# Streaming the query units ahead of the last four tiles of u, and turning u's own rows after the keys and values

## The chip, the cores and the metric

The kernel runs on all 8 cores of one Trainium2 chip, the same program on each. A core computes its own 64 tokens of the 512; nothing is exchanged between cores. The metric is the device time in microseconds of the slowest core, lower is better.

## The reference

The reference is one encoder block in float32 (D = 2048, 512 tokens). Cut to what matters here:

```python
h = rms_norm(x, norm1_g)
proj = h @ w_in                      # u (1024) | q (1024) | k (128) | v (128) | two gates (2 x 2048)
y_a = s5_mixer(u, ...)               # state space scan over all 512 tokens, then GLU
y_b = sink_window_attention(q, k, v) # window of 128 keys
merged = sigmoid(gate_a) * (y_a @ w_a) + sigmoid(gate_b) * (y_b @ w_b)
x = x + merged @ w_o
h2 = rms_norm(x, norm2_g)
x = x + (silu(h2 @ w_gate) * (h2 @ w_up)) @ w_down
return rms_norm(x, normf_g)
```

u is needed by every core for all tokens before its own, since the scan starts at token 0. All the other projections are needed for the core's 64 tokens alone (keys and values for 64 more).

## The kernel before, in words

**Weights.** Every weight but that of u is streamed in units of 128 x 2048 float32 (1 MB). A ring in SBUF has 16 places at the start (the list `PLACES`; some are lent away or come later), and SyncE issues one transfer per unit in the order of `UNITS`. Unit n goes into the place whose last unit is the oldest, and its issue waits on the semaphore `units_done` until that last unit is used up (`load`, line 389 issues). Units 0 to 7 are q's (`ring<-w_q`), 8 and 9 the keys' and values' (`ring<-w_k`), 10 to 41 the gates' (`ring<-w_g`). Unit 16 goes where unit 0 was, unit 18 where unit 2 was, and so on: units 16 and 17 wait for q's first pair of units, 18 and 19 for its second, 20 to 23 for the third and fourth, 24 and 25 for the keys and values. From unit 54 on (`CLOSE`, w_a) a transfer is also held until the third one before it has landed (line 387).

**TensorE.** u is computed over all 512 tokens in 8 tiles of 128 tokens x 512 columns (`TILES`; one PSUM bank each, `u_bank`), in 16 steps over k. Each tile and step takes three matmuls (line 982: high and low parts of x and w). In the last step, k = 15, the three matmuls of one tile stand together. Behind the fourth tile stand q's first pair of units (`stream("q0", 0, 1)`, 16 matmul instructions in the trace, line 1003) and the sums of squares (lines 1044 to 1048, `ssq_done`), and then the last four tiles. After u, TensorE walks the hand-written list `ORDER`: the rest of q, `u_turn` (the 64 own rows of u are transposed into the bank side0, line 1103), `kv` (lines 1091 and 1093), `tab0` (tables of powers for the scan, line 1139), then the gates' units between further pieces of the scan (`past0` and so on).

**The other engines.** ScalarE copies the u tiles out of PSUM (lines 514, 524, 528; semaphore `u_out`), scaled by the roots that VectorE makes from the sums of squares, copies the turned rows (`u_turned`, line 551), the tables (`v_t`, line 576) and q's block (`g_sb`, line 545). VectorE makes the keys and values (lines 755, 756) and later does the scan. GpSimd duplicates the keys (`k_dup`, line 445) and spreads the powers. Bank side0 is taken by `u_turn` only when ScalarE has copied six tiles out (`take(0, ...)`, `u_out` 6), side1 and side2 by `tab0` after the seventh and the eighth.

Of the kernel before, what the change touches and what calls it, by code (L numbers as in the profile page):

```python
# [53 lines left out]
def chain(jobs):  # L54

    out = [jobs[0]]
    for a, b in zip(jobs, jobs[1:]):
        n = DEPTH_OF[b[0]] // UK
        out += [f"{b}:0-1", f"turn {a}", f"{b}:1-{n}"]
    return out  # L60
# [2 lines left out]
DEPTH_OF = {"q": KT, "g": KT, "b": HT, "l": HT, "a": HT, "o": KT, "F": KT, "d": FT}  # L63
FFN = DFF // NB

ORDER = ["q0:0-1", "q0:1-4", "u_turn", "kv", "tab0", "g0:0-1", "turn q0", "past0", "tab1", "g0:1-2", "past1", "tab2", "g0:2-3", "past2", "tab3",
# [6 lines left out]
ORDER += ["turn l0"] + chain(["a0", "a1"]) + ["turn a1"] + chain(["o0", "o1"]) + ["turn o1"]  # L73
_ff = chain([f"F{n}" for n in range(FFN)])
ORDER += [_ff[0], "norm2"] + _ff[1:4] + ["resid"] + _ff[4:] + [f"turn F{FFN - 1}"] + ["d0:0-11", "d1:0-1", "turn d0", "d1:1-4", "squares",
                                                                     "d1:4-11", "ends", "out"]


UNITS, INDEX, BLOCK, BEGUN = [], {}, {}, {}
for _step in ORDER:  # L80
    _job, _, _part = _step.partition(":")
# [87 lines left out]
def build(nc, x_t, weights, lam_p, b_p, c_p, vecs_p, sinks_p, ident_p, bias_p, u_s, out_t):  # L169
    with ExitStack() as ctx:  # L170
# [15 lines left out]
        for g, (_, n, x_kb, w_kb) in enumerate(GROUPS):  # L186
            x_raw.append(at(f"x_raw{g}", [P, n, T], x_kb))
            x_low.append(at(f"x_low{g}", [P, n, T], x_kb, F32R))
            w_raw.append(at(f"w_raw{g}", [P, HT, n * P], w_kb))
            w_low.append(at(f"w_low{g}", [P, HT, n * P], w_kb, F32R))  # L190
# [70 lines left out]
        def banks(name, n):  # L261
            return [ctx.enter_context(nc.psum_tensor(f"{name}{i}", [P, NB], F32)) for i in range(n)]

        acc, turn, side = banks("acc", 2), banks("turn", 2), banks("side", 4)
# [42 lines left out]
        def arrived(u):  # L307

            return raw_here[PLACE[u]], 16 * (NTH[u] + 1)
# [8 lines left out]
        def k_tiles(tile, width):  # L318
            return tile[:, :].rearrange("p (k n) -> p k n", n=width)
# [39 lines left out]
        def _(sp):  # L359
# [37 lines left out]
            for g, (k0, n, _, _) in enumerate(GROUPS):  # L397
                if k0 >= 12:

                    sp.wait_ge(k_done, k0 - 10)  # L400
                sp.dma_start(x_raw[g][:, :, TOK:], x_t[:, k0:k0 + n, 0:T - TOK]).then_inc(x_here[g], 16)
                sp.dma_start(x_raw[g][:, :, 0:TOK], x_t[:, k0:k0 + n, T - TOK:]).then_inc(x_here[g], 16)
                w_k = weights["u"][:, :, P * k0:P * (k0 + n)].rearrange("c p n -> p c n")
                if g == 0:
                    sp.dma_start(w_raw[g][:, 0:4, :], w_k[:, 0:4, :]).then_inc(w_here[g], 16)
                    sp.dma_start(w_raw[g][:, 4:8, :], w_k[:, 4:8, :]).then_inc(w_here0, 16)
                else:
                    sp.dma_start(w_raw[g][:, :, :], w_k).then_inc(w_here[g], 16)
                if g == 2:
                    sp.dma_start(bb[:, 0:2, :, :], b_p).then_inc(b_here, 16)  # L410
# [10 lines left out]
        def _(pool):  # L421
# [18 lines left out]

            for step in ORDER:
                if step == "kv":
# [29 lines left out]
        def _(act):  # L472
# [73 lines left out]

            for step in ORDER:
                kind, _, rest = step.partition(" ")
# [104 lines left out]
        def _(dve):  # L653
# [94 lines left out]

            for step in ORDER:
                kind, _, rest = step.partition(" ")  # L750
# [210 lines left out]
        def _(pe):  # L961
# [4 lines left out]
            def take(bank, sem_, value):  # L966

                pe.wait_ge(*free[bank])
                free[bank] = (sem_, value)
                return side[bank]  # L970
# [6 lines left out]
            def u_part(i, k, hi_x, hi_w, start=False, stop=False):  # L977

                j, n = TILES[i]
                x = (xk_hi[k % 2][:, :] if hi_x else x_of(x_low, k))[:, P * j:P * j + P]  # L980
                w = wk_hi[k % 2][:, NB * n:NB * n + NB] if hi_w else w_of(w_low, k)[:, 4 * n:4 * n + 4, :]
                return mm(u_bank[i][:, :], x, w, start=start, stop=stop)  # L982

            def stream(job, i0, i1):

                nb, kt = BLOCK[job], DEPTH_OF[job[0]]
                if i0 == 0:
                    pe.wait_ge(*fed[job[0]])
                    if nb >= 2:
                        pe.wait_ge(g_ready, nb - 1)  # L990
                    else:
                        pe.wait_ge(u_out, 2 + nb)
                for i in range(i0, i1):
                    us = [INDEX[job, i, e] for e in range(2)]
                    for u in us:
                        pe.wait_ge(*arrived(u))
                    for j in range(UK):
                        k = UK * i + j
                        for e, u in enumerate(us):
                            if us[1] == len(UNITS) - 1 and j == UK // 2:  # L1000
                                pe.wait_ge(last_here[e], 16)
                            rows = slice(64 * e, 64 * e + 64)
                            ins = mm(acc[nb % 2][rows, :], still[job[0]][:, k, :], k_tiles(ring[PLACE[u]], NB)[:, j, :],  # L1003
                                     start=k == 0, stop=k == kt - 1)
                    ins.then_inc(units_done, 2)
# [5 lines left out]
            for k in range(KT):  # L1011
                pe.wait_ge(xhi_ready, k + 1)
                pe.wait_ge(whi_ready, k + (2 if k else 1))
                if k < KT - 1:
                    for i in range(len(TILES)):
                        if k == 0 and i == 4:
                            pe.wait_ge(whi_ready, 2)
                        u_part(i, k, True, True, start=k == 0)
                    pe.wait_ge(wlo_ready, k + 1)
                    for i in range(len(TILES)):  # L1020
                        u_part(i, k, True, False)
                    pe.wait_ge(xlo_ready, k + 1)
                    for i in range(len(TILES)):
                        ins = u_part(i, k, False, True)
                    ins.then_inc(k_done, 1)
                else:

                    for i in range(len(TILES)):
                        u_part(i, k, True, True)
                        pe.wait_ge(wlo_ready, k + 1)  # L1030
                        u_part(i, k, True, False)
                        pe.wait_ge(xlo_ready, k + 1)
                        u_part(i, k, False, True, stop=True).then_inc(tile_done, 1)
                        if i == 3:

                            pe.wait_ge(xg_ready, KT)
                            stream("q0", 0, 1)
                            pe.wait_ge(ones_ready, 1)
                            pe.wait_ge(sqk_added, KT - 1)
                            out_ = take(3, var_ready, 1)  # L1040
                            own_sq, prev_sq = sq_all[:, 0:TOK], sq_all[:, T - TOK:]
                            for e, part in enumerate((prev_sq, own_sq)):
                                rows = slice(64 * e, 64 * e + 64)
                                mm(out_[:, rows], ones[:, :], part, start=True, stop=True)
                                mm(out_[rows, P + 4:P + 5], part, ones[:, 0:1], start=True, stop=True)
                                mm(out_[rows, P + 5:P + 6], own_sq, ones[:, 0:1], start=True, stop=True)
                            for j in range(QT):
                                ins = mm(out_[:, P + j:P + j + 1], sq_all[:, P * j:P * j + P], ones[:, 0:1],
                                         start=True, stop=True)
                            ins.then_inc(ssq_done, 1)  # L1050

            def add_squares(n):

                if n == 0:
                    take(2, var_ready, 2)
                pe.wait_ge(sq_ready, n + 1)
                for h in range(2):
                    k0 = 8 * n + 4 * h
                    ins = mm(side[2][:, 0:4 * TOK], ones[:, :], sq[:, k0:k0 + 4, :].rearrange("p k t -> p (k t)"),
                             start=k0 == 0, stop=k0 == 12)  # L1060
                return ins
# [256 lines left out]
```

## Time and profile before

| | us |
|---|---|
| three runs: median (lowest to highest) | 740.82 (728.38 to 757.17) |
| the profiled execution, its own time | 724.75 |
| span of its slowest core (core 5) | 722.9 |
| spans of all cores | 719.7 to 722.9 |
| TensorE busy | 596.9 (83%) |
| VectorE busy | 200.6 (28%) |
| ScalarE busy | 107.6 (15%) |
| moved by DMA | 236.63 MB, mean 327 GB/s |

All rows quoted below come from that one profiled execution; the times in them are microseconds from the start of the core's span. The time of the execution is 1.85 us more than the span of its slowest core. The DMA share of a stretch is the mean busy share of the core's 16 DMA engines; 1.00 means that there was always work for all of them.

### The profile page before, as it was taken

How to read it: one execution, taken by the hardware profiler on the slowest of the kernel's cores; microseconds unless marked ns; L12 is line 12 of the kernel's file. 1: busy time of each engine (PE TensorE's matmuls, PEld its weight loads, DVE VectorE, ACT ScalarE, POOL GpSimd, SP SyncE). 2: the span in 40 equal slices, each digit the busy share in tenths (PEclk: the TensorE clock that was granted, in tenths of full speed). 3: DMA queues.
4: the chain of work that ended last, by engine and by line, in shares of the span. 5: the costliest groups of instructions: out<-in, count | busy, mean ns of one | idle time of the engine just before them, and what ended most of it. 6: DMA issues, size and time to landing. Idle time of an engine off the chain costs nothing.

```text
span 722.9 us, 7485 instructions; the slowest of 8 cores (719.7 to 722.9 us)
## 1 busy us (share of the span) xinstructions
PE 596.9 (83%) x3029; PEld 271.2 (38%) x3029; DVE 200.6 (28%) x421; ACT 107.6 (15%) x196; POOL 22.6 (3%) x35
## 2 busy tenths in 40 slices
PE   9999999999969378999997788766776767677675
PEld 7888856544434122333242222222222222222221
DVE  4997510499999711010100000000000000000002
ACT  5544441143121010010110000000000000001000
POOL 0000002023010000000000000000000000000000
PEclk9999999999989789888788778998889899989999
DMA  7999999999999999999999999999999999999994
GB/s 220 289 294 347 342 310 329 341 341 342 342 327 301 328 325 338 343 343 340 342 341 340 336 342 341 347 334 339 335 345 347 335 345 336 346 334 345 336 343 143
DMA packets 44753, 236.63 MB, mean 327 GB/s; under 512 B 6416, under 2 KB 15760, under 8 KB 17968
## 3 DMA queue, kind: packets, MB, share of 16 engines
q1 hardware_dynamic: 43648, 233.85, 96.1%
q10 hardware_dynamic: 864, 1.72, 0.8%
q0 software_dynamic: 208, 0.59, 0.4%
q8 instruction: 24, 0.39, 0.3%
q14 instruction: 9, 0.07, 0.0%
HBM read 235.56 MB, written 0.52 MB: 327 GB/s over the span
## 4 chain that ended last, share of the span: by engine, by line
DMA 48%; PE 36%; DVE 13%; issue 1%; SPq 1%; ACT 1%; DVEq 0%; ACTq 0%
PE acc L1003 20%; DMA ring<-w_d 19%; DMA ring<-w_U 13%; DMA ring<-w_G 13%; PE side L982 5%; DVE tmp L148 3%; PE turn L982 3%; PE acc L982 3%; DVE own L149 2%; DMA w_raw<-w_u 2%; DVE own L151 2%; DMA bias<-bias_p 2%; PE turn L1235 1%; DVE power L337 1%; DVE b_tmp L338 1%
## 5 line engine op out<-in xcount | busy, mean ns | idle before, releaser
L1003 PE MATMUL acc<-ring,xg 128*64 128x512 f32 x1024 | 269.7, 678 | 49.6 <-DMA ring<-w_U 49.1
L1003 PEld LDWEIGHTS acc<-ring,xg 128*64 128x64 f32 x1024 | 84.0, 153 | 214.2 <-issue 213.2
L1003 PE MATMUL acc<-ring,m_t 128*64 128x512 f32 x352 | 92.0, 669 | 38.9 <-DMA ring<-w_d 37.4
L951 DVE SCALAR_TENSOR_TENSOR s_c<-s_b,turn 128x256 f32<-128x256 f32 x11 | 4.6, 421 | 230.4 <-ACT s_b L642 230.4
L1003 PEld LDWEIGHTS acc<-ring,m_t 128*64 128x64 f32 x352 | 30.9, 151 | 97.9 <-issue 96.2
L1003 PE MATMUL acc<-ring,mrg 128*64 128x512 f32 x128 | 33.1, 683 | 1.5 <-DVE mrg L941 1.5
L545 ACT ACTIVATE g_sb<-acc,col 128x512 f32<-128x512 f32 x11 | 7.6, 689 | 154.6 <-PE acc L1003 152.9
L697 DVE TENSOR_TENSOR w_low<-w_raw,wk_hi 128x1024 fp32r<-128x1024 f32 x16 | 19.6, 1225 | 19.0 <-ACT wk_hi L495 16.3
L982 PE MATMUL side<-wk_hi,xk_hi 128*128 128x512 f32 x64 | 20.3, 393 | 0.2 <-ACT wk_hi L495 0.2
L982 PE MATMUL side<-w_low,xk_hi 128*128 128x512 f32 x64 | 20.1, 391 | 0.1
L982 PE MATMUL side<-wk_hi,x_low 128*128 128x512 f32 x64 | 20.0, 389 | 0.0
L1235 PEld LDWEIGHTS turn<-ident,g_sb 128*128 128x128 f32 x96 | 10.4, 144 | 23.9 <-issue 17.3
L917 DVE SCALAR_TENSOR_TENSOR g_sb<-acc,resid 128x512 f32<-128x512 f32 x1 | 0.7, 692 | 65.5 <-PE acc L1003 65.5
L1235 PE MATMUL turn<-ident,g_sb 128*128 128x128 f32 x96 | 16.4, 296 | 2.9 <-ACT g_sb L545 2.9
L1003 PEld LDWEIGHTS acc<-ring,mrg 128*64 128x64 f32 x128 | 10.1, 153 | 22.8 <-issue 21.0
L1003 PE MATMUL acc<-ring,ya 128*64 128x512 f32 x64 | 15.9, 654 | 2.2 <-DVE ya L933 2.2
L896 DVE SCALAR_TENSOR_TENSOR g_sb<-acc,resid 128x256 f32<-128x256 f32 x2 | 0.8, 418 | 58.8 <-PE acc L1003 58.8
L487 ACT ACTIVATE xk_hi<-x_raw,vecs 128x512 fp32r<-128x512 f32 x16 | 11.6, 724 | 35.3 <-PE side L982 35.2
L495 ACT ACTIVATE wk_hi<-w_raw 128x1024 fp32r<-128x1024 f32 x15 | 15.8, 1050 | 4.3 <-DMA w_raw<-w_u 4.3
L1003 PE MATMUL acc<-ring,yb 128*64 128x512 f32 x64 | 14.4, 597 | 0.7 <-ACT yb L599 0.7
L148 DVE TENSOR_TENSOR tmp<-tmp,a_dup 128x512 f32<-128x512 f32 (+1 forms) x30 | 14.2, 473 | 0.9
L149 DVE TENSOR_TENSOR own<-own,tmp 128x256 f32<-128x256 f32 x30 | 13.7, 456 | 1.0
(225 smaller groups left out, 533.6 us busy)
## 6 DMA issues: line engine op xcount, KB each, us to landing
ring<-w_G SPq DMA_DIRECT2D x44, 1024.0 KB, 9.1
ring<-w_U SPq DMA_DIRECT2D x44, 1024.0 KB, 9.2
ring<-w_d SPq DMA_DIRECT2D x42, 1024.0 KB, 9.3
ring<-w_g SPq DMA_DIRECT2D x32, 1024.0 KB, 13.7
ring<-w_o SPq DMA_DIRECT2D x16, 1024.0 KB, 9.2
ring<-w_q SPq DMA_DIRECT2D x8, 1024.0 KB, 19.5
ring<-w_b SPq DMA_DIRECT2D x8, 1024.0 KB, 16.7
ring<-w_a SPq DMA_DIRECT2D x8, 1024.0 KB, 9.1
```

The costliest lines, as they stand in the source:

```text
L148: mine(v.tensor_tensor(t, prev.unsqueeze(2).to_broadcast(shape), a.unsqueeze(1).to_broadcast(shape), ALU.mult))
L149: mine(v.tensor_tensor(into, cur, t[:, :, 0], ALU.add))
L151: return v.tensor_tensor(by_part, by_part, t[:, :, 1].rearrange("p n (r g) -> p n r g", r=2)[:, :, ::-1, :], ALU.add)
L337: mine.count(v.tensor_tensor(power[:, gs, :, new], power[:, gs, :, old], a_re, ALU.mult))
L338: mine(v.tensor_tensor(t, power[:, gs, :, old], a_im, ALU.mult))
L487: run(xk_hi[k % 2][:, :], x_of(x_raw, k), ACT.Copy, scale=vecs[:, k:k + 1]).then_inc(xhi_ready, 1)
L495: run(w_hi, w_of(w_raw, k), ACT.Copy).then_inc(whi_ready, 1)
L545: run(g_sb[nb % 2][:, :], acc[nb % 2][:, :], ACT.Copy, scale=scale).then_inc(g_ready, 1)
L697: v.tensor_tensor(w_of(w_low, k), w_of(w_raw, k), wk_hi[k % 2][:, :].bitcast(F32).rearrange("p (c n) -> p c n", n=P), ALU.subtract).then_i ...
L982: return mm(u_bank[i][:, :], x, w, start=start, stop=stop)
L1003: ins = mm(acc[nb % 2][rows, :], still[job[0]][:, k, :], k_tiles(ring[PLACE[u]], NB)[:, j, :], start=k == 0, stop=k == kt - 1)
L1235: ins = flip(turned_into[:, i], g_sb[nb % 2][:, P * i:P * i + P], ident[:, :])
```

## The change

Two edits, both on the order in which TensorE gets its work. Inside k = 15, behind the sums of squares, the other three pairs of q's units are streamed too, so that they stand ahead of the last four tiles of u. And in `ORDER`, `u_turn` moves behind `kv`. No matmul is added or taken away, and the order of the units, and so the order of the transfers on SyncE, is the same.

```diff
-ORDER = ["q0:0-1", "q0:1-4", "u_turn", "kv", "tab0", "g0:0-1", "turn q0", ...
+ORDER = ["q0:0-4", "kv", "u_turn", "tab0", "g0:0-1", "turn q0", ...
...
                                 ins = mm(out_[:, P + j:P + j + 1], sq_all[:, P * j:P * j + P], ones[:, 0:1],
                                          start=True, stop=True)
                             ins.then_inc(ssq_done, 1)
+                            stream("q0", 1, 4)
```

TensorE, inside k = 15, behind the sums of squares: before, the 12 matmuls of the last four tiles stand there (`turn` and `side` are the banks of those tiles), and the second pair of q's units (ring_51, ring_52) behind them.

```order
208 L1048 MATMUL side<-ones,sq_all 128x1 x4
209 L982 MATMUL turn<-wk_hi_104,xk_hi_102 128x512
210 L982 MATMUL turn<-w_low_100,xk_hi_102 128x512
211 L982 MATMUL turn<-wk_hi_104,x_low_98 128x512
...
220 L982 MATMUL side<-wk_hi_104,x_low_98 128x512
221 L1003 MATMUL acc<-ring_51,xg 64x512
222 L1003 MATMUL acc<-ring_52,xg 64x512
```

After the change, the same place of TensorE's program:

```order
208 L1048 MATMUL side<-ones,sq_all 128x1 x4
209 L1003 MATMUL acc<-ring_51,xg 64x512
210 L1003 MATMUL acc<-ring_52,xg 64x512
...
232 L1003 MATMUL acc<-ring_56,xg 64x512
233 L982 MATMUL turn<-wk_hi_104,xk_hi_102 128x512
```

All three pairs (24 rows here) moved up by the 12 rows of the tiles, and the tiles moved down by the 24.

TensorE, from the end of q's units to the first gate unit (ring_57 and ring_58 hold the keys' and values' weights, ring_62 the first gate unit), before:

```order
244 L1003 MATMUL acc<-ring_56,xg 64x512
245 L1103 MATMUL side<-ident,u_own 64x64 x16
246 L1091 MATMUL side<-xg,ring_57 64x128 x32
247 L1093 MATMUL side<-ring_58,xg 64x128 x32
248 L1139 MATMUL side<-ident,power 128x128 x8
249 L1003 MATMUL acc<-ring_62,xg 64x512
```

And after the change:

```order
244 L982 MATMUL side<-wk_hi_104,x_low_98 128x512
245 L1092 MATMUL side<-xg,ring_57 64x128 x32
246 L1094 MATMUL side<-ring_58,xg 64x128 x32
247 L1104 MATMUL side<-ident,u_own 64x64 x16
248 L1140 MATMUL side<-ident,power 128x128 x8
249 L1003 MATMUL acc<-ring_62,xg 64x512
```

The last tile of u now stands directly ahead of the keys and values, and the turn of u's own rows directly ahead of `tab0`. From row 248 on the two programs are the same; the other engines' programs are the same throughout.

## Rows read from the trace of the kernel before

**Rows 1.** The page: the slices' DMA share and rate, and the chain's shares.

```profile
DMA  7999999999999999999999999999999999999994
GB/s 220 289 294 347 342 310 329 341 341 342 342 327 301 328 325 338 343 343 340 342 341 340 336 342 341 347 334 339 335 345 347 335 345 336 346 334 345 336 343 143
DMA 48%; PE 36%; DVE 13%; issue 1%; SPq 1%; ACT 1%; DVEq 0%; ACTq 0%
```

**Rows 2.** The chain that ended last, in order of time: start us, us, what.

```profile
98.42 0.98 PE side L1048 x8
99.41 0.80 PE turn L982 x3
100.21 2.07 PE side L982 x9
102.28 10.45 PE acc L1003 x48
112.73 1.08 PE side L1103 x32
...
142.91 0.95 PE side L1153 x32
143.88 0.69 DVE prods L772
...
255.28 5.35 PE acc L1003 x16
...
379.84 9.52 DMA ring<-w_G
...
704.20 7.57 DMA ring<-w_d
...
711.91 3.67 PE acc L1003 x16
```

**Rows 3.** Stretches of core 5: us, busy of PE, PEld, DVE, ACT, POOL, clock, DMA share, GB/s.

```profile
104.00:106.00 2.00, 2.00 (x12) 0.70 (x10) 0.00 (x0) 1.95 (x5) 0.00 (x0) 1.00 0.85 352
106.00:108.00 2.00, 2.00 (x12) 0.72 (x10) 0.00 (x0) 0.61 (x2) 0.00 (x0) 1.00 0.59 160
108.00:110.00 2.00, 2.00 (x14) 0.59 (x10) 0.00 (x0) 0.00 (x0) 0.00 (x0) 1.00 0.98 414
110.00:112.00 2.00, 2.00 (x12) 0.70 (x10) 0.00 (x0) 0.00 (x0) 0.00 (x0) 1.00 1.09 426
...
120.00:222.00 102.00, 94.57 (x798) 46.04 (x796) 82.37 (x168) 29.30 (x64) 20.03 (x27) 0.97 0.99 337
...
380.00:700.00 320.00, 235.07 (x874) 79.43 (x874) 9.22 (x21) 11.88 (x22) 0.00 (x0) 0.86 1.00 340
```

**Rows 4.** SyncE's issues of units 16 and 17, of 18 and 19, and of 36.

```profile
97.09 0.85 SPq L389 DMA_DIRECT2D ring<-w_g  x2
...
105.90 0.80 SPq L389 DMA_DIRECT2D ring<-w_g  x2
...
160.98 0.80 SPq L389 DMA_DIRECT2D ring<-w_g  x2
```

**Rows 5.** Line 389, issue to landing: units 16 and 17; 18 and 19; 36.

```profile
DMA to landing us min/median/max: 8.9/10.7/12.6
...
DMA to landing us min/median/max: 6.8/8.2/9.6
...
DMA to landing us min/median/max: 9.0/9.0/9.0
```

**Rows 6.** The same stretch on core 4, then core 6; below, core 6's units 36 and 37.

```profile
104.00:108.00 4.00, 4.00 (x22) 1.33 (x20) 0.00 (x0) 1.78 (x3) 0.00 (x0) 1.00 0.29 111
108.00:112.00 4.00, 4.00 (x20) 1.29 (x18) 0.00 (x0) 0.00 (x0) 0.00 (x0) 1.00 0.77 250
...
104.00:108.00 4.00, 4.00 (x20) 1.29 (x18) 0.00 (x0) 2.05 (x4) 0.00 (x0) 1.00 0.34 133
108.00:112.00 4.00, 4.00 (x22) 1.39 (x20) 0.00 (x0) 0.00 (x0) 0.00 (x0) 1.00 0.54 186
...
DMA to landing us min/median/max: 9.7/11.3/12.9
```

**Rows 7.** SyncE's waits from 222 to 380 us: total us, times, longest.

```profile
SPq L387 <- DMA ring<-w_o: 45.5, 16, 4.9
SPq L389 <- PE acc L1003: 0.9, 3, 0.3
```

**Rows 8.** ScalarE in order of time: start us, us, line, what.

```profile
104.76 1.85 ACT L528 ACTIVATE u_past<-side,rs 128x512 f32<-128x512 f32 x3
113.85 0.60 ACT L551 ACTIVATE u_turned<-side 128x512 f32<-128x512 f32 x1 [7.25 <-PE side L1103]
121.63 1.09 ACT L576 ACTIVATE v_t<-side 128x512 f32<-128x512 f32 x2 [7.18 <-PE side L1139]
122.60 0.69 ACT L545 ACTIVATE g_sb<-acc,rs 128x512 f32<-128x512 f32 x1
```

**Rows 9.** TensorE in order of time.

```profile
113.74 3.71 PE L1091 MATMUL side<-xg,ring 128*64 128x128 f32 x64
117.28 3.66 PE L1093 MATMUL side<-ring,xg 128*64 128x128 f32 x64
120.88 1.09 PE L1139 MATMUL side<-ident,power 128*128 128x128 f32 x8
```

**Rows 10.** The cores: span and mean granted clock.

```profile
core 4: 722.6 us, clock 0.908
core 5: 722.9 us, clock 0.896
core 6: 722.6 us, clock 0.879
```

More of the change, by code:

```diff
@@ L64 @@
 FFN = DFF // NB
-ORDER = ["q0:0-1", "q0:1-4", "u_turn", "kv", "tab0", "g0:0-1", "turn q0", "past0", "tab1", "g0:1-2", "past1", "tab2", "g0:2-3", "past2", "tab3",
+ORDER = ["q0:0-4", "kv", "u_turn", "tab0", "g0:0-1", "turn q0", "past0", "tab1", "g0:1-2", "past1", "tab2", "g0:2-3", "past2", "tab3",
          "g0:3-4", "past3", "b_turn", "power1", "g1:0-1", "turn g0", "bu0", "bu1", "g1:1-2", "bu2", "bu3",
```

## Prediction

> **What bounds the kernel now.** I read the page first: its row of DMA shares stands at 9 in nearly every slice and the chain that ended last is DMA for 48% [rows 1]. The chain in order of time then says where which limit holds [rows 2]. Up to 143.9 us it is TensorE; from there to 255 it is mostly VectorE's scan, and then TensorE again, which works off units that have landed. At 379.84 it changes to the transfers and stays with them to the last unit; 3.67 us of matmul and a tail of a few us follow 711.91. In 380 to 700 the DMA share is 1.00 at 340 GB/s [rows 3]. So the end comes when the last byte comes, and what counts is not how long TensorE works but how long the DMA engines stand empty, wherever that is, as long as the lead won there is still there at 380.
>
> The stretches of core 5 show such a hole at one place [rows 3]: the share is 0.85 in 104 to 106 and 0.59 in 106 to 108. From 120 to 222 it is 0.99. The issues tell what the hole is [rows 4, 5]: units 16 and 17 go out at 97.09, when q's first pair is used up, and land by 110.1; the next issue, unit 18, comes only at 105.90, when q's second pair is used up, and it lands 6.8 us later. A unit (1.05 MB) takes 3.1 us at 340 GB/s, so 3.7 us pass between an issue and the first moment at which its data can keep the engines full. 105.90 is 4.1 us ahead of the landing of unit 17, and the engines run partly dry before that landing.
>
> **Edit 1: three pairs of q ahead of the last four tiles.** Nothing is added; 12 matmuls are moved behind 48. They last from 99.41 to 102.28, 2.87 us [rows 2]. So q's second, third and fourth pair are each used up 2.87 us earlier and units 18 to 23 are issued that much earlier: 18 at 103.03, 7.1 us ahead of the landing of 17 where 3.7 are needed. The hole on core 5 then closes. Its size is (0.15 + 0.41) x 2 us = 1.1 us.
>
> What the moved tiles cost: they end at 112.7 in place of 102.2. Four banks stay taken for 10.5 us longer and ScalarE copies them later; the last three copies take 1.85 us together [rows 8]. The tiles end about 0.7 us apart, a copy is 0.6 to 0.7 us, so the last is out by about 114. Who waits for it: `u_turn` (six tiles out) and `tab0` (all eight). Ahead of both now stand the keys and values, 7.2 us of TensorE which need none of those banks [rows 9], so `u_turn` would start at 120 with 6 us to spare. That is what hides the later copies; without edit 2, `u_turn` would stand at 112.7 and wait for about 1 us. q's block copy on ScalarE (`g_sb`, at 122.60 [rows 8]) comes behind the table copies as before and does not move. I cost all this at nothing.
>
> **Edit 2: u_turn behind kv.** 1.08 us of matmul [rows 2] change places with 7.2 us. The keys' and values' places are free 1.1 us earlier, units 24 and 25 are issued that much earlier, and GpSimd's two `k_dup` transfers and the spreading of powers too. The copy of the turned rows on ScalarE moves from 113.85 to about 121, directly ahead of the first table's copies at 121.63, which it ends at about the moment these are wanted; if it held them up, by at most its 0.60 us [rows 8], this would be the ring's time alone, as `past0` has the 3.65 us of a gate pair and q's turn ahead of it. Zero from below, 0.6 from above; I take zero. From `tab0` on TensorE has the same work at the same time, so VectorE's scan starts where it did.
>
> **Does the lead last to 380?** Three places could take it back. (a) Units up to 53 are released by TensorE at unchanged times from unit 26 on, so a lead of the transfers eats into their reserve. The thinnest one I found is unit 36: issued at 160.98, landed 9.0 us later [rows 4, 5]. With the lead of 1.1 us that is 7.9, still over the 6.8 at which unit 18 ran dry. (b) From unit 54 on each issue waits for the landing of the third before it, so the lead is handed on; TensorE's release held SyncE there for 0.9 us in all, in three waits [rows 7]. (c) From 255 to 380 TensorE lags behind the landed units and catches up at 379.84; it will catch up about 1 us later, at no cost.
>
> **Sum.** Core 5: 722.9 - 1.1 = 721.8. Cores 4 and 6 have larger holes [rows 6]: on core 4 (0.71 + 0.23) x 4 = 3.8 us, on core 6 (0.66 + 0.46) x 4 = 4.5 us. There the gain is bounded by the 2.87 us of the move; at unit 36 of core 6, 9.7 - 2.87 = 6.8 is just enough. Both go from 722.6 to about 719.7 [rows 10]. The slowest core stays core 5, at 721.8, and the execution at 724.75 - 1.1 = 723.6. The three runs shown have a median 16 us above the profiled execution and spread over 29 us, far more than the effect; carried over to that median the forecast is 740.82 - 1.1 = 739.7.
>
> **The rivals.**
>
> *The hole is paid back anyway (0.30): no change, 740.8.* Behind the hole core 5 moves 414 and 426 GB/s [rows 3]; the mean of the four rows is (352 + 160 + 414 + 426) / 4 = 338, no less than the 340 of the long stretch. If the memory behind the core, and not its DMA engines, is the limit, a moment's emptiness costs core 5 nothing. Against it: in the same 8 us core 4 is at 111 and 250 GB/s [rows 6], so bytes were lost somewhere.
> The Trainium skill (HBM Reference, Specifications) says that two cores share one HBM domain and that a core streaming alone gets well above its share of about 358 GB/s. By that rule the hole of a core is partly its neighbour's gain, and closing both at once gives back only what the pair as a whole did not move. The trace agrees with the rates above 410 beside a neighbour that was nearly idle; which cores are pairs it does not show.
> Taking 4 and 5 as neighbours, their bytes in 104 to 112 (core 5: 338, core 4: 180 GB/s) are 162 short of 680, or 8 x 162 / 680 = 1.9 us for each; this lies between the other two cases.
>
> *The larger gain (0.15): -2.9 us, 737.9.* If the slowest core is bound by its neighbours' rate, or if it is core 4 or 6 that ends last in another execution, the full 2.87 us count. Against it: core 5 is last here and its own hole is 1.1.
>
> *Slower (0.07).* The one mechanism that I see is the late copying: TensorE stands at `u_turn` or `tab0` until ScalarE has emptied the banks of the last tiles. It has 6 us to spare. Beyond that each us delays `past3` and the whole scan, and with it all releases from unit 26 on; the transfers notice it once unit 36's reserve is gone, that is after another 7.9 - 6.8 = 1.1 us. So it decides from about 7 us of lateness on; with 10 us it would give +2 to 3 us (743 to 744), and to cost 2% it would need over 20. ScalarE has only 1.85 us of such copies behind one another and was idle for 7.25 us after them [rows 8], which is why I give it little.
>
> **How the numbers follow.** The hole closes and the lead is kept: 0.48. Paid back: 0.30. Larger gain: 0.15. Slower: 0.07. All four lie within 3 us of one another, and a change of less than 2% (14.8 us) can't be told from none by a measurement of this kernel. Faster by over 2% would need five times the largest hole: 0.03, for what the measurement does. Slower by over 2%: 0.04, the far end of the late copies and the same share for the measurement. Within 2%: 0.93. The range has to take in the spread of the runs: from 722.0, which is the profiled execution less 2.8, to 756.0, about the highest run less 1.1. The effect itself I expect between -2.9 and +0.6 us.
>
> **What would show each step right or wrong.** In the changed trace unit 18 is issued near 103.0 on core 5 and the shares of 104 to 108 are over 0.95; if they are and the landing of the last unit (711.8) does not come earlier, the hole was paid back. TensorE has no gap between 99 and 143, above all none ahead of lines 1104 and 1140; a gap there would be the slower rival. The copy of the turned rows stands near 121 on ScalarE and the table copies start by 121.7. Units 24 and 25 go out about 1.1 us earlier. Unit 36 is issued at 161 as before and lands in 7 to 8 us; landing in 6.8 or less would say that the lead was cut off there. The prediction would be wrong as a whole if the scan on VectorE started at another time than 143.9, since that would mean that a wait was moved that I have not seen.

## The result, and the profile after the change

| | before | changed | 
|---|---|---|
| median of 20 runs each, us | 731.14 | 739.03 |
| lowest to highest, us | 728.38 to 757.58 | 727.72 to 754.43 |
| ratio, 95% interval | 1 | 1.0067, 1.0036 to 1.0098 |
| the profiled execution, its own time, us | 724.75 | 738.55 |

The changed kernel is slower by 0.7%. The ratio leaves out, on both sides, executions more than 1.5% above the fastest of the same kernel and those in which one half of the chip (cores 0 to 3 or 4 to 7) took over 1% longer at a lower clock, which is why it is smaller than that of the medians, while the counts of pairs of cores further down take in every execution (without the ones left out here 0 to 7% of the pairs of before are long, and 28 and 35% of those of the changed kernel). I had forecast -1.1 us and had put 0.07 on slower.

The cores of the changed kernel's profiled execution, span and mean granted clock:

```profile
core 0: 726.5 us, clock 0.874
core 1: 728.2 us, clock 0.878
core 2: 721.4 us, clock 0.873
core 3: 724.2 us, clock 0.873
core 4: 735.3 us, clock 0.874
core 5: 736.8 us, clock 0.878
core 6: 725.4 us, clock 0.939
core 7: 722.4 us, clock 0.943
```

Two neighbouring cores, 4 and 5, end at 735.3 and 736.8 us, 13 to 14 us above their spans before [rows 10]. Cores 2, 3, 6 and 7 are 1.2 to 2.8 us above theirs, cores 0 and 1 some 6 us (720.8 and 721.5 before). So most of the loss is not in the kernel's work as such, it is something that befell one pair; what cores 0 and 1 lost, no run explains. The stretches of core 5 (columns as in [rows 3]) show what befell it:

```profile
101.00:103.00 2.00, 2.00 (x12) 0.72 (x10) 0.17 (x1) 1.36 (x3) 0.00 (x0) 1.00 1.01 344
103.00:105.00 2.00, 2.00 (x10) 0.66 (x8) 0.00 (x0) 0.00 (x0) 0.00 (x0) 0.81 0.95 328
105.00:107.00 2.00, 2.00 (x10) 0.58 (x8) 0.00 (x0) 0.00 (x0) 0.00 (x0) 0.81 1.04 336
...
120.00:144.00 24.00, 24.00 (x238) 13.83 (x234) 6.21 (x12) 5.03 (x9) 5.77 (x12) 0.81 1.00 319
144.00:200.00 56.00, 56.00 (x400) 25.49 (x397) 44.49 (x99) 17.28 (x31) 10.71 (x14) 0.81 0.85 266
200.00:230.00 30.00, 27.53 (x188) 11.76 (x184) 23.34 (x45) 5.80 (x22) 2.77 (x1) 0.81 1.00 329
```

The column ahead of the DMA share is TensorE's granted clock. At 103 us it falls from 1.00, the level of 2.4 GHz, to 0.81, which is neither of the two levels (0.50 would be 1.2 GHz), and stays at 0.81 in all of these rows. The engine had run without a gap since 10 us: four of u's tiles, q's first pair, the sums, and from 98.5 on q's other three pairs. Core 4 fell at the same time. Before the change, the same stretches of core 5 had a clock of 1.00 up to 200 us:

```profile
144.00:200.00 56.00, 54.85 (x462) 25.39 (x460) 53.12 (x115) 18.09 (x33) 11.20 (x14) 1.00 0.99 342
```

In this stretch TensorE gives the ring's places back. At 0.81 everything on it is stretched, as the chain of core 5 in order of time shows (start us, us, what):

```profile
97.50 0.98 PE side L1048 x8
98.49 11.76 PE acc L1003 x48
110.24 1.00 PE turn L982 x3
111.25 2.36 PE side L982 x9
113.61 4.36 PE side L1092 x64
117.97 4.20 PE side L1094 x64
122.17 1.23 PE side L1104 x32
123.40 1.20 PE side L1140 x8
124.60 4.36 PE acc L1003 x16
...
264.61 2.85 PE side L1200 x54
...
321.59 3.37 PE acc L1003 x15
324.96 8.25 DMA ring<-w_G
```

q's 48 matmuls take 11.76 us where they took 10.45 [rows 2], and one pair of a gate's units 4.36 us where it took 3.58:

```profile
121.97 3.58 PE acc L1003 x16
```

On VectorE the last products of the past (line 772) start at 150.8 in place of 143.9. `tab0` starts at 123.4, 2.5 us later than before [rows 9], and TensorE stays on the chain to 219 us (before, the scan took over at 143.9). The releases come later and later and the DMA engines run dry: 266 in place of 342 GB/s over 144 to 200, which is 56 x 76 / 342 = 12.4 us of transfers. SyncE's issues there have no reserve left; the three between 160 and 175 us land this many us after their issue (unit 36 had 9.0 [rows 5]):

```profile
DMA to landing us min/median/max: 5.4/5.7/9.2
```

From 325 us on the transfers set the end, as before from 380 [rows 2], and what was lost by then stays lost.

What I had predicted of the order itself did happen. SyncE issues units 18 and 19 of core 5 at 102.1 us; I had forecast 103.0, but the sums end 0.9 us earlier in this execution:

```profile
102.11 1.67 SPq L389 DMA_DIRECT2D ring<-w_g  x2
```

and the hole of [rows 3] and [rows 6] is closed. ScalarE copies u's last tiles and the turned rows without a wait of TensorE:

```profile
112.70 1.84 ACT L528 ACTIVATE u_past<-side,rs 128x512 f32<-128x512 f32 x3
123.44 0.60 ACT L551 ACTIVATE u_turned<-side 128x512 f32<-128x512 f32 x1 [8.90 <-PE side L1104]
```

One more thing happens to the clock at this place. On some cores, whether or not their neighbour does the same, it drops to 0.50, the level of 1.2 GHz, right behind the sums, whose matmuls write one or 64 columns, and is back at 1.00 some 3 us later. In the changed kernel this happened on cores 1 and 6, here on core 1:

```profile
98.00:100.00 2.00, 2.00 (x10) 0.90 (x11) 1.24 (x2) 0.32 (x1) 0.00 (x0) 0.64 0.97 352
100.00:102.00 2.00, 2.00 (x7) 0.51 (x6) 0.99 (x4) 1.70 (x3) 0.00 (x0) 0.51 0.98 328
102.00:104.00 2.00, 2.00 (x12) 0.70 (x10) 0.00 (x0) 0.23 (x1) 0.00 (x0) 1.00 0.87 291
```

In the kernel before it happened on cores 4 and 6 (0.57 on average over 99 to 103 us), the two with the larger holes of [rows 6]: their last four tiles took 4.4 us in place of 2.87, and units 18 and 19 went out at 106.7 and 107.0.

### The profile page after: what moved, and what is told of

The parts are those of the page before. It is cut to its first block, busy times and chain, and to the rows that moved or that the text cites. A ratio compares the mean times of both kernels' runs of the same rounds, so it can differ in the third digit from the quotient of the medians.

```text
span 736.8 us, 7485 instructions; the slowest of 8 cores (721.4 to 736.8 us)
## 1 busy us (share of the span) xinstructions
PE 606.9 (82%) x3029; PEld 275.9 (37%) x3029; DVE 200.6 (27%) x421; ACT 108.2 (15%) x196; POOL 21.9 (3%) x35
## 4 chain that ended last, share of the span: by engine, by line
DMA 54%; PE 36%; DVE 7%; issue 1%; ACT 1%; SPq 0%; DVEq 0%
DMA ring<-w_d 19%; DMA ring<-w_U 18%; PE acc L1003 17%; DMA ring<-w_G 17%; PE side L982 6%; PE turn L982 3%; PE acc L982 3%; DVE tmp L148 2%; PE side L1140 1%; PE side L1129 1%; PE side L1154 1%; DVE own L149 1%; DVE own L151 1%; PE turn L1236 1%; DMA w_raw<-w_u 1%
## 5 line engine op out<-in xcount | busy, mean ns | idle before, releaser
L1003 PE MATMUL acc<-ring,xg 128*64 128x512 f32 x1024 | 273.7, 685 | 63.4 <-DMA ring<-w_U 61.7
L1003 PE MATMUL acc<-ring,m_t 128*64 128x512 f32 x352 | 94.5, 687 | 35.7 <-DMA ring<-w_d 34.1
L1003 PE MATMUL acc<-ring,mrg 128*64 128x512 f32 x128 | 27.9, 594 | 1.5 <-DVE mrg L941 1.5
L1003 PE MATMUL acc<-ring,yb 128*64 128x512 f32 x64 | 17.5, 704 | 0.7 <-ACT yb L599 0.7
L1003 PE MATMUL acc<-ring,ya 128*64 128x512 f32 x64 | 14.2, 595 | 2.2 <-DVE ya L933 2.2
L1003 PE MATMUL acc<-ring,zz 128*64 128x512 f32 x32 | 9.9, 780 | 4.6 <-DVE zz L870 4.6
```

## How the experiments are read

Each run gives the span of every core. I name the pairs of q's units that TensorE streams behind the sums or the tiles "the float32 stream"; a pair of cores is another thing. The spans go by pairs of cores (0 and 1, 2 and 3, ...): the longer span of a pair is either near that of an undisturbed core or some 10 us above. In the first series of experiments the 140 pairs of the kernel before reach up to 728.2 us and then go on at 732.3, with nothing between; I count a pair as long from 731 us on. The third and the last series ran on chips on which everything takes some 12 us longer; there I count from 740 us, and the two groups are less clearly apart.

| kernel | long pairs | median of the other pairs, us |
|---|---|---|
| before, first series | 21 of 140 (15%) | 723.3 |
| changed (20 runs, another chip) | 34 of 80 (42%) | 725.7 |
| edit 1 alone | 24 of 48 (50%) | 723.3 |
| edit 2 alone | 7 of 48 (15%) | 722.8 |
| changed, hole kept | 15 of 48 (31%) | 723.6 |
| one pair moved | 19 of 48 (40%) | 723.5 |
| before, second series | 4 of 48 (8%) | 725.3 |
| q behind all tiles | 15 of 32 (47%) | 726.0 |
| before, last series | 16 of 144 (11%) | 735.3 |
| changed again | 20 of 48 (42%) | 735.0 |
| before with the sums last | 26 of 52 (50%) | 735.1 |
| two tiles between | 9 of 48 (19%) | 735.9 |
| sums behind all of q | 3 of 48 (6%) | 735.4 |
| keys and values there (second series) | 8 of 24 (33%) | 726.8 |
| before, third series, from 740 us | 8 of 116 (7%) | 735.7 |
| changed with small matmuls ahead of the sums | 26 of 48 (54%) | 737.8 |
| before with small matmuls ahead of the sums | 13 of 32 (41%) | 737.6 |
| changed with small matmuls at 50 us | 18 of 48 (38%) | 736.3 |
| before with small matmuls at 50 us | 18 of 48 (38%) | 736.7 |

An execution is as slow as its slowest pair, so 15% of pairs make 1 - 0.85 to the fourth power = 48% of the executions long (16 of 35 counted), and 42% make 89% (18 of 20 counted). So about half of the executions of the kernel before have no long pair, and nearly all of the changed kernel have one, which fits the 8 us between the medians of the first table.

A long span and an early fall of the clock go together in the traces: the 14 pairs whose clock fell to 0.81 ahead of 111 us are all long. Of the other pairs in the 18 traces only five reach the bounds: two that fell at 128 us (e8) and 133 us (e12), and three without a fall up to 240 us, one in e6 and two in e7.

## Experiments: which edit, and is it the filled hole

Theory A was that q's float32 pairs, standing ahead of 103 us in place of u's last tiles, bring the early fall of the clock. Theory B: the filled hole of the DMA engines brings it. Theory C: the place of `u_turn`.

**e1_pairs_only**: edit 1 without edit 2.

```diff
-ORDER = ["q0:0-1", "q0:1-4", "u_turn", "kv", ...
+ORDER = ["q0:0-4", "u_turn", "kv", ...
+                            stream("q0", 1, 4)
```

> Edit 1 alone: the three pairs of q ahead of the last four tiles, u_turn ahead of kv as before. Theory A (what TensorE runs just before 103 us, q's float32 pairs in place of the end of u's tiles, makes the granted clock of a pair of cores fall to 0.81 there more often): like the changed kernel, +0.5 to +1%, and pairs of cores with spans of 732 us or more in most executions. Theory B (the closed hole of the DMA engines, so more load in 104 to 108 us, brings the fall): the same, since this closes the hole too. Theory C (the place of u_turn matters): no slower than before.

Measured 1.0108 (1.0071 to 1.0144); in its profiled execution all four pairs fall to 0.81 between 102 and 104 us.

**e2_turn_only**: edit 2 without edit 1.

```diff
-ORDER = ["q0:0-1", "q0:1-4", "u_turn", "kv", ...
+ORDER = ["q0:0-1", "q0:1-4", "kv", "u_turn", ...
```

> Edit 2 alone: u_turn behind kv, q's pairs as before. Theories A and B: as before within 0.3%, since neither TensorE's work up to 112 us nor the releases of units 18 to 23 change. Theory C: +0.5 to +1%, as the changed kernel.

Measured 1.0015 (0.9964 to 1.0065), 15% long pairs. The interval of the ratio alone reaches close to what the changed kernel lost, but the share of long pairs is that of before: theory C falls.

**e3_held**: the changed order, the ring's places given back one step later.

```diff
-                    ins.then_inc(units_done, 2)
+                    if not (job == "q0" and i == 1):
+                        ins.then_inc(units_done, 2)
...
+                        if i == len(TILES) - 1:
+                            ins.then_inc(units_done, 2)
```

> The changed kernel's order on TensorE, but the places of q's second, third and fourth pair are given back one step later each (about 106.4, 109.9 and 112.7 us), so the hole of the DMA engines at 104 to 108 us is there again as before. Theory A (TensorE's order brings the early fall of the clock): still +0.5 to +1%, pairs of cores at 732 us or more as often as with the changed kernel. Theory B (the filled hole brings it): as before within 0.3%.

Measured 1.0031 (0.9972 to 1.009), which does not tell the two apart; the 31% of long pairs are nearer to the changed kernel's than to 15%. The hole was there, here on its core 1:

```profile
104.00:108.00 4.00, 4.00 (x22) 1.35 (x20) 0.00 (x0) 0.00 (x0) 0.00 (x0) 1.00 0.20 74
108.00:112.00 4.00, 4.00 (x20) 1.79 (x17) 0.00 (x0) 0.40 (x1) 0.00 (x0) 1.00 0.74 236
```

**e4_one_pair**: only the second pair of q ahead of the last four tiles.

```diff
-ORDER = ["q0:0-1", "q0:1-4", ...
+ORDER = ["q0:0-2", "q0:2-4", ...
+                            stream("q0", 1, 2)
```

> Only the second pair of q is moved ahead of the last four tiles; the third and fourth stay behind them. Unit 18 goes out at 103.0 us in place of 105.9, so the hole is closed, while TensorE runs 3.6 us of float32 pair and then the tiles up to about 105. Theory B (filled hole): +0.5 to +1%. Theory A (order on TensorE): between before and the changed kernel, nearer to before, 0 to +0.5%.

Measured 1.0077 (1.0023 to 1.0132), 40% long pairs, more than theory A had said. One pair of q behind the sums is enough.

**e6_filler**: the order of before, and 1 MB more for the DMA engines in the hole.

```diff
+                if u == 17:
+                    sp.dma_start(u_s[...][:, :, 0:256], weights["g"][0]...).then_inc(fill, 16)
```

> The kernel before with one transfer more: behind unit 17 SyncE copies 1 MB from the weights to an unused buffer in HBM, which fills the hole of the DMA engines at 104 to 108 us; TensorE's program is the same. It computes the same output. Theory B (the filled hole brings the early fall): pairs of cores at 731 us or more in 40 to 50%, the median +1%. Theory A (TensorE's work up to 103 us): 15% as before, and +0 to +3 us for the transfer.

Measured 1.005 (1.003 to 1.007). The transfer cost more than I had allowed: the pairs moved up as a block (median of all 24: 730.0 us against 725.5), and none stands apart from the rest, the longest being 732.6. The shares of its stretch 104 to 108 are 0.94 to 1.05 on the eight cores. No fall before 195 us in its trace. Theory B had +1% with 40% of the pairs apart; with six executions this speaks against it, and e5 decides.

**e5_q_behind**: no pair of q inside k = 15; tiles, sums, then all of q.

```diff
-                        if i == 3:
-                            pe.wait_ge(xg_ready, KT)
-                            stream("q0", 0, 1)
+                        if i == 7:
```

> No pair of q inside k = 15: the 24 matmuls of all eight tiles, then the sums of squares, then all of q, then u_turn and kv. Up to 103 us TensorE has then one pair of q less than before. If q's float32 pairs ahead of 103 us bring the early fall of the clock (theory A), pairs of cores with spans of 731 us or more should be rarer than the 15% of the kernel before (21 of 140), near none; the other pairs pay for units 16 and 17, which go out about 5 us later, with +2 to +4 us. Theory B (filled hole of the DMA engines): rarer too, as the hole is larger. Theory D (chance, or no link to what stands ahead of 103 us): 15% or more.

Measured 1.0088 (1.0058 to 1.0118), 47% long pairs; the others +0.7 us where I had expected +2 to +4. It settles theory B: the hole is larger here, two pairs of cores fell inside it, at 102 to 103 us, and long pairs are no rarer. On core 5:

```profile
100.00:104.00 4.00, 4.00 (x20) 1.23 (x18) 0.42 (x2) 3.90 (x7) 0.00 (x0) 0.92 0.24 80
104.00:108.00 4.00, 4.00 (x18) 1.32 (x16) 0.00 (x0) 0.92 (x2) 0.00 (x0) 0.81 1.01 307
```

It broke theory A as I had put it, by the amount of q's work ahead of 103 us. My expectation of one pair less than before was miscounted: the stream starts at 97.4 to 98.4 us here, so some 1.3 to 1.6 pairs lie ahead of 103, about as many as before (1.2) and fewer than in the changed kernel (2.3), and still long pairs are as frequent as in the latter. That a stream of q just ahead of 103 us brings the fall was not excluded yet.

**e7_held_all** and **e8_kv_there2**: the changed order with all places given back at the last tile; and the keys and values in the place of the pairs.

```diff
-                    ins.then_inc(units_done, 2)
+                    if not (job == "q0" and i >= 1):
+                        ins.then_inc(units_done, 2)
+                        if i == len(TILES) - 1:
+                            ins.then_inc(units_done, 6)
```

> TensorE's program of the changed kernel, but the places of q's second to fourth pair are given back together at the last tile (112.7 us), so the hole of the DMA engines is about 7 us wider than before. Theory A: pairs with the early fall as often as with the changed kernel (about 40%), and all pairs +4 to +7 us for the hole. Theory B: no more than 15%.

```diff
-ORDER = ["q0:0-1", "q0:1-4", "u_turn", "kv", "tab0", ...
+ORDER = ["q0:0-1", "kv", "q0:1-4", "u_turn", "tab0", ...
+                            keys_values()
```

> The keys and values stand behind the sums of squares (99.8 to 107 us), then the last four tiles, then q's other three pairs and u_turn; SyncE loads their two units third and fourth. So neither q's float32 pair nor the tiles run in 99.4 to 103 us, but matmuls of 64 columns by 128. Theory A, if any float32 work there brings the early fall: about 40% of the pairs; if it is the pair of q alone: 15% or fewer. Theory B: units 18 and 19 go out at 103.5 and 107, the hole is nearly closed, about 40%.

e7: 1.0095 (1.0072 to 1.0118), its pairs spread evenly from 728 to 736 us, so that long ones can't be counted; no fall near 103 in its trace. So it tells nothing on the theories; all its pairs carry the wider hole (median of all 20: 732.2 us against 725.5), as expected. e8: 1.0104 (1.0068 to 1.0139), 8 of 24 pairs long; one pair fell at 128 us. So none fell at 103, and yet long pairs are far from rare.

## Experiments: what the fall follows

Next, stretches of small matmuls (16 of one column, about 4 us): ahead of the sums in the changed kernel (e10) and in the one before (e9), then at 50 us in the changed one (e12) and in the one before (e11).

```diff
+                            for _ in range(16):
+                                mm(out_[:, 256:257], sq_all[:, 0:P], ones[:, 0:1], start=True, stop=True)
```

> The changed kernel with 16 matmuls of one column put ahead of the sums of squares (about 4 us in which TensorE's array does little; nothing of the output changes), so that q's last three pairs start at about 102.5 us in place of 98.4. Theory A (what TensorE streams between 98 and 103 us decides whether a pair of cores falls to 0.81 at 103): pairs at 731 us or more in 15% or fewer, where the changed kernel has 44%; the time within 0.3% of before. Theory E (the fall at 103 has nothing to do with TensorE's work there): 40% of the pairs as with the changed kernel, and +1% or more.

> The kernel before with the 16 small matmuls ahead of the sums of squares. Theory A: the early fall, 15% of the pairs in the kernel before, becomes rarer, under 8%; the pairs without it +0 to +3 us, since units 18 to 23 go out 4 us later. Theory E: 15% as before.

```diff
+                if k == 8:
+                    for _ in range(16):
+                        mm(u_bank[0][:, 0:1], ones[:, :], col[:, 7:8], start=False, stop=False)
```

> The changed kernel with the same 16 small matmuls, adding zeros, between the eighth and the ninth step of u, at about 50 us. All later work moves 4 us back. If all of the work since the start counts (theory F), the early fall is rarer too, 15% or fewer of the pairs; if only the work of the last few us ahead of 103 counts (theory A), 40% as with the changed kernel, unless the move by 4 us alone brings the end of u's tiles there, in which case between the two.

> The kernel before with the 16 small matmuls between the eighth and the ninth step of u. Theory F (all work since the start counts): pairs at 731 us or more under 8%, and a median below that of the kernel before where the lost 4 us are hidden by the ring. Theory A: 15% as before, +0 to +3 us.

Measured: e10 1.0075 (1.0042 to 1.0107), e9 1.007 (1.0043 to 1.0098), e12 1.0041 (1.0007 to 1.0076, where the changed kernel has 1.0065), e11 1.0041 (1.0015 to 1.0068). No version gained. On this chip the spans of the four run on without a gap, so that long pairs can't be told apart; counted from 740 us all four have 38 to 54% against 7% of before, e9 and e11 too, in which all four tiles stand between the sums and the stream. The added matmuls cost something of their own. In the traces of e9 and e10 they leave every core at 0.50 for some 7 to 10 us, and in e9 the transfers run nearly dry behind that, as on its core 0:

```profile
104.00:108.00 4.00, 4.00 (x12) 3.33 (x12) 2.23 (x5) 1.66 (x4) 0.00 (x0) 0.50 0.67 244
108.00:112.00 4.00, 4.00 (x17) 1.81 (x18) 0.00 (x0) 3.80 (x6) 0.00 (x0) 0.87 0.03 14
```

What e11 lost, its trace doesn't show: it is of an execution without the loss. As tests of A, E and F the four are inconclusive. But the trace of e12 gave the clue. On its core 2 the sums end and the stream begins at 105.30 (chain in order of time, then the stretches):

```profile
104.31 0.98 PE side L1052 x8
105.30 7.07 PE acc L1004 x29
```

```profile
106.00:108.00 2.00, 2.00 (x12) 0.72 (x10) 1.94 (x4) 0.77 (x2) 0.00 (x0) 1.00 0.99 315
108.00:110.00 2.00, 2.00 (x12) 0.59 (x8) 0.00 (x0) 1.17 (x2) 0.00 (x0) 0.96 1.01 221
110.00:112.00 2.00, 2.00 (x10) 0.66 (x8) 0.00 (x0) 0.00 (x0) 0.00 (x0) 0.81 0.88 250
```

The fall has moved with the program, to just under 110. It isn't tied to 103 us; it comes 4 to 5 us after the float32 stream begins. And in the changed kernel, e1, e3, e4, e5 and e7, what stands directly ahead of that stream is the sums of squares; in the kernel before, u's tiles stand between. That is theory G: the early fall comes out of a float32 stream that starts directly behind the sums. The last series was made to test it. (e10, whose stream also starts there, had no fall in its one trace; a second pair of e12's fell at 133 us.)

**e16_sums_last**: the order of before, the sums moved behind the last tile.

```diff
                             stream("q0", 0, 1)
-                            pe.wait_ge(ones_ready, 1)
+                        if i == 7:
+                            pe.wait_ge(ones_ready, 1)
```

> The kernel before with the sums of squares moved behind the last tile of u, so they stand directly ahead of q's last three pairs; the order of tiles and pairs is that of before. Theory G: the early fall in about 40% of the pairs, a few us after 102, and +1%. Theory A (it is the pair in place of the tiles): 15% as before, within 0.3%.

Measured 1.008 (1.0047 to 1.0112), 50% long pairs. On its core 2 the sums end and the stream begins at 102.13, and the fall lies near 107:

```profile
101.15 0.98 PE side L1049 x8
102.13 11.16 PE acc L1003 x45
```

```profile
104.00:106.00 2.00, 2.00 (x12) 0.60 (x10) 0.82 (x3) 1.91 (x3) 0.00 (x0) 1.00 1.00 344
106.00:108.00 2.00, 2.00 (x12) 0.71 (x10) 0.00 (x0) 1.93 (x4) 0.00 (x0) 0.89 0.99 279
108.00:110.00 2.00, 2.00 (x12) 0.56 (x10) 0.00 (x0) 1.31 (x3) 0.00 (x0) 0.81 0.94 369
```

Tiles and pairs stand here as before the change, only the sums have moved, and it has the whole loss; its other pairs are as fast as those of before (735.1 against 735.3).

**e13_sums_behind**: the changed order, the sums behind all of q and ahead of the last tiles.

```diff
-                            stream("q0", 0, 1)
+                            stream("q0", 0, 4)
...
-                            stream("q0", 1, 4)
```

> All four pairs of q are streamed in one piece behind u's fourth tile, then the sums of squares, then the last four tiles; u_turn behind kv as in the changed kernel. Theory G (the early fall of the granted clock comes out of the float32 stream that begins directly behind the sums, 4 to 5 us after its start): no early fall near 103 us, pairs with spans as short as the shortest of the kernel before in 85% or more, and a time equal to before or 1 us below it, since units 18 to 23 go out 6 us earlier. Theory A (float32 pairs ahead of 103 us at all): 40% of the pairs with the early fall, +1%.

Measured 0.9994 (0.9963 to 1.0024), 6% long pairs. All of q now runs in one piece (chain of its core 3):

```profile
93.91 13.88 PE acc L1003 x64
107.79 0.36 PE side L1044 x2
...
110.15 0.80 PE turn L982 x3
```

Its clock stays at 1.00 throughout, with the hole closed:

```profile
104.00:108.00 4.00, 4.00 (x20) 1.28 (x16) 0.00 (x0) 0.00 (x0) 0.00 (x0) 1.00 0.99 342
108.00:112.00 4.00, 4.00 (x29) 3.49 (x29) 1.40 (x4) 0.32 (x1) 0.00 (x0) 1.00 1.00 342
```

So 14 us of float32 stream, from 93.9 to 107.8, bring no early fall when u's tiles stand ahead of it: this and e16 rule out theory A in its other form too.

**e14_two_tiles**: the sums, two tiles, q's three pairs, two tiles.

```diff
+                        if i == 5:
+                            stream("q0", 1, 4)
```

> Sums, two of u's last four tiles, q's three pairs, the other two tiles. Theory G in its strict form (nothing between sums and stream): 15% of the pairs, as before. If the length of what stands between counts: between 15 and 40%.

Measured 1.004 (1.0008 to 1.0073), 19% long pairs. By number that can't be told from the 11% of before, but in its trace two of four pairs fell at about 105, the stream having begun at 100.1 to 101.0. So two tiles (1.5 us) between are not enough to prevent it.

**e15_changed_again**: no edit, the changed kernel on the chip of this series.

> The changed kernel again, as the measure for the other three on the same chip: pairs with the early fall in about 40%, +0.4 to +1%.

Measured 1.0065 (1.0039 to 1.009), 42% long pairs, as in the first measurement.

Over all traces: with the stream directly behind the sums (changed, its repeat, e1, e3, e4, e5, e7, e10, e12, e16), the clock of 12 of 40 pairs fell 4 to 6 us after the stream's start. With all four tiles between, or without the sums there (before, e2, e6, e9, e11, e13), that of 0 of 24. Only other falls were seen in the latter: at 151 (e2), 184 (e13), 195 us and later.

The drops to 0.50 divide the first group further. In 23 of its 40 pairs at least one core dropped to 0.50 behind the sums, and none of these fell early; of the 17 in which none dropped, 12 did. In the second group 7 pairs had no such drop, and none of them fell early. The drop itself cost little where it lasted 3 us: cores 4 and 6 of before had it and ended with core 5, which had not.

## Why the prediction was wrong, step by step

- *What bounds the kernel, and where.* Right: TensorE to 143.9, the scan, then the transfers to the end; a loss ahead of 325 us stayed to the end on core 5.
- *The hole closes.* Right as an event: unit 18 goes out at 102.1, the shares are near 1. The lead that it was said to need, 3.7 us, was not the measure: unit 18 of the kernel before had 4.1, and the engines ran partly dry. And the larger holes of cores 4 and 6 came with a clock of 0.50 over 99 to 103 us, which [rows 6] begin too late to show.
- *Its size, 1.1 us on core 5 and up to 2.87 on others.* Wrong in size. The pairs without the fall have the same median in e1 as in the kernel before, 723.3 us, and with the hole kept (e3) 723.6; e13 closes the hole, avoids the fall and measures 0.9994. The gain is between 0 and a few tenths of a us, as the rival "paid back" said. In the changed kernel's trace core 2 has 721.4 us, before 720.2. That shared memory is what pays it back was argued, not shown; and in 108 to 112 us, where core 5 moved over 410 GB/s, core 4 moved 250 [rows 6] and was not "nearly idle".
- *Late copies of the last tiles, cost nothing.* Right: no wait at `u_turn` or `tab0`. With it the slower rival, as I had written it, is refuted: the loss has another mechanism.
- *"From `tab0` on TensorE has the same work at the same time, so VectorE's scan starts where it did."* This is the step that failed. The work is the same, the time is not: in about four pairs of cores of ten in place of one or two, the clock falls early to 0.81 (at 103 us in the trace), and TensorE needs 1.22 times as long (4.36 us a pair of units in place of 3.58) for as long as it sets the end. Line 772 of the scan's past started at 150.8, not 143.9, the very sign that I had named for a prediction wrong as a whole. I had read the granted clock of [rows 3] and taken it as given; the same fall stands in the trace of before at 195 us on cores 0 and 1, which still end at 720.8 and 721.5, and later on others. Its place was the risk, and my slower rival should have been that: a pair with the early fall ends about 11 us later (736.7 against 725.7, the medians of long and other pairs of the changed kernel).
- *The effect, -2.9 to +0.6 us.* It is 0.0067 x 731 = +4.9 us. The direction was wrong and the size is eight times that of the +0.6 I had allowed. The median of 739.03 lies within 722 to 756 only because that range was made for the spread of the runs, and near the forecast of 739.7 by luck: that one started from a median of three runs 9.7 us too high.

What stays open: why a stream that starts out of the sums brings the fall, and one that starts out of u's tiles does not. The runs show the sequence and the frequency, not the cause; nor do they show why a pair with one core at 0.50 is spared. The small matmuls of e9 to e12 gave no answer, and their loss in e11 is unexplained; the falls that the kernel before has in 8 to 15% of its pairs were not caught in its one trace. None of the versions beats the kernel before; e13 equals it.

## What to carry to other kernels

An edit that only reorders matmuls can cost some 1% with no new wait anywhere: look at the span of every core and at the granted clock by stretch, for the stage in which TensorE still sets the end, before explaining anything by waits. Where a stretch of one-column matmuls stands between dense work, try its place: here moving it alone took the share of pairs that lost about 10 us from 11 to 50% (e16), and with another order from 42 to 6% (e13). Look also at the two cores of a pair one by one: the drop to 0.50 came core by core, the fall to 0.81 always on both. And a hole in the transfers of a single moment need not be worth its length; measure what closing it gives before paying for it with another order.

## What the runs showed that I had not expected

The granted clock falls to 0.81 on both cores of a pair at once (102.8 and 103.0 us in the changed kernel's cores 4 and 5) while the other pairs stay free of it, and lasts over 100 us; and no pair fell early in which one core had just dropped to 0.50. The share of pairs to which it happens early follows the order of some 10 us of TensorE's work: 31 to 50% with the float32 stream directly behind the sums, 19% with two tiles between, 6 to 15% with four tiles between or the sums behind the stream (the runs with small matmuls, with the places held to the last tile and with the keys and values there left aside). And 1 MB copied within HBM at the place of the hole cost all pairs 4.5 us.
